# Output product of the recurrence: split weights and split gated values; result in four stores

### What does this kernel compute?

```python
def rglru_mixer(h, w_in, conv_w, conv_b, w_gates, b_gates, lru_lambda, w_out):
    u = h @ w_in                                  # 1024 -> 2 * 1280
    y_br = gelu(u[..., :1280])
    xc = conv4(u[..., 1280:]) + conv_b
    r, i = sigmoid(gates of xc)                   # 5 blocks of 256
    a = exp(-8 * r * softplus(-lru_lambda))
    hs = scan(a, sqrt(1 - a * a) * (i * xc))      # over the 256 tokens
    return (hs * y_br) @ w_out                    # 1280 -> 1024

x = x + g_m * mix                                 # then RMS norm, modulation, SwiGLU, ...
...
return h_res + rmsnorm_2(f, n_ffn_post)           # the result, 256 x 1024
```

### Which lines change?

The stage lru_out is no longer plain. Its weights are split by `make_high` and `make_low`, its moving operand is a new pair `XGh`, `XGl` (in the places of `YB` and `XC`): ACT copies each gated tile to `XGh`, DVE subtracts to `XGl` (`gated_low`), and PE waits for `xc_lo`. The order of this new work in lru_y is written out by hand, by `GATED_AT` and in `beside`. lru_gates gets 8 modulation tiles for 6 and lru_y 6 for 8. At the end, tile 5 goes from PE and ACT to DVE, and the result leaves in four stores of two tiles.

```diff
+GATED_AT = {7: range(4), 8: range(4, 8), 9: (8, 9)}
...
-          Phase("lru_gates", "gates", 10, "XC", (4,), mods=6, plain=True, **seq),
-          Phase("lru_y", "act", 10, "HX", mods=8, plain=True, **seq),
-          Phase("lru_out", "resid", 8, "XC", (5, 5), norm="ffn0", mods=8, plain=True, **seq),
+          Phase("lru_gates", "gates", 10, "XC", (4,), mods=8, plain=True, **seq),
+          Phase("lru_y", "act", 10, "HX", mods=6, plain=True, **seq),
+          Phase("lru_out", "resid", 8, "XG", (5, 5), norm="ffn0", mods=8, **seq),
...
+        XGh, XGl = tiles("xc_hi", [P, LT, SEQ], 10, F32R), tiles("xc_lo", [P, LT, SEQ], 0, F32R)
...
-            for k in range(DT8):
-                if k < 6:
-                    sp.wait_ge(side["x_out"], k + 1)
-                else:
-                    sp.wait_ge(x_new, 8 * x_no["fpost1"] + k - 5)
-                sp.dma_start(out[:, k, :], X[:, k, META:]).then_inc(stored, 16)
-            sp.wait_ge(stored, 16 * DT8)
+            for k, copied, added in ((0, 2, 0), (2, 4, 0), (4, 5, 1), (6, 5, 3)):
+                sp.wait_ge(side["x_out"], copied)
+                if added:
+                    sp.wait_ge(x_new, 8 * x_no["fpost1"] + added)
+                sp.dma_start(out[:, k:k + 2, :], X[:, k:k + 2, META:]).then_inc(stored, 16)
+            sp.wait_ge(stored, 16 * 4)
...
 def last_x():
-                for j in range(3):
-                    pe.matmul(B[1 + j][:, :], ident, X[:, 2 * j:2 * j + 2, META:], start=True, stop=False)
-                for j in range(3):
-                    pe.wait_ge(side["x_part"], 2 * j + 2)
-                    pe.matmul(B[1 + j][:, :], ident, S8[:, 2 * j:2 * j + 2, META:], start=False, stop=True)                        .then_inc(side["x_sum"], 1)
+                groups = ((B[1][:, :], 0, 2), (B[2][:, :], 2, 4), (B[3][:, 0:SEQ], 4, 5))
+                for b, k, n in groups:
+                    pe.matmul(b, ident, X[:, k:n, META:], start=True, stop=False)
+                for b, k, n in groups:
+                    pe.wait_ge(side["x_part"], n)
+                    pe.matmul(b, ident, S8[:, k:n, META:], start=False, stop=True).then_inc(side["x_sum"], 1)
...
-            run("lru_out", (side["lru_y32"], 0))
+            run("lru_out", (side["xc_lo"], 0))
...
 ScalarE, recurrence_beside
+                act.wait_ge(side["bias_out"], 16)
                 for t in range(LT):
                     act.wait_ge(bank_free[p.bank[t]], p.use[t] + 1)
                     act.activation(YB[:, t, :], YB[:, t, :], ACT.Gelu_apprx_tanh).then_inc(side["lru_gelu"], 1)
-                run(name)
+                    for k in GATED_AT.get(t, ()):
+                        act.wait_ge(side["lru_y32"], k + 1)
+                        act.copy(XGh[:, k, :], XC[:, k, :]).then_inc(side["xc_hi"], 1)
+                    make_high(p.seq[t].g + HI_AHEAD)
...
-            for k in range(6):
+            for k in range(5):
                 act.wait_ge(side["x_sum"], k // 2 + 1)
                 act.copy(X[:, k, META:], B[1 + k // 2][...]).then_inc(side["x_out"], 1)
...
 VectorE, cut() of tile()
-                    if not (p.spare and x is p.seq[0]):
+                    if not (p.spare and x is p.seq[0]) and p.name != "lru_y":
                         make_low(dve, x.g + LO_AHEAD)
...
+                def gated_low(t):
+                    dve.wait_ge(side["xc_hi"], t + 1)
+                    low(XGl[:, t, :], XC[:, t, :], XGh[:, t, :]).then_inc(side["xc_lo"], 1)
...
                     if c == 6:
                         scan(LT - 1)
-                    for t in {7: range(4), 8: range(4, 8), 9: (8, 9)}.get(c, ()):
+                    for t in GATED_AT.get(c, ()):
                         gated(t)
+                    for t in GATED_AT.get(c - 1, ()):
+                        gated_low(t)
+                    for i in {7: (0, 1), 8: (2, 3), 9: (4,)}.get(c, ()):
+                        make_low(dve, by["lru_out"].seq[i].g)
+                    if c == LT - 1:
+                        for t in GATED_AT[c]:
+                            gated_low(t)
...
-            for k in range(DT8):
-                ins = tt(S8[:, k, META:], M[:, k, META:], RSTD[:, 0:SEQ], ALU.mult)
...
+            for k in range(5):
+                rooted(k).then_inc(side["x_part"], 1)
+            own.mark(rooted(5))
+            own.mark(rooted(6))
+            own.wait(back=1)
+            added(5)
+            own.mark(rooted(7))
+            own.wait(back=1)
+            added(6)
+            own.wait()
+            added(7)
```

More of the change, by code:

```diff
@@ L367, in two_layer_pair @@
             "c_wide", "x_norm", "x_in", "x_shift", "x_part", "x_sum", "x_out", "gate_tanh", "gate_in", "gate_a", "gate_m2", "gate_sqrt",
-            "lru_gelu", "lru_y32",
+            "lru_gelu", "lru_y32", "xc_hi", "xc_lo",
             "bias_cols", "bias_edge", "bias_sum", "bias_row", "bias_out", "att_s", "att_max", "att_exp", "att_p", "att_t", "att_pt",
@@ L393, in two_layer_pair @@
         raw_buf = {p.raw_of: p.raw_rhs for p in ph if p.raw}
-        rhs_of = {"H": (Hh, Hl), "XC": (XC,), "HX": (HX,), "F": (Fh, Fl), "Y": (Yh, Yl), "M": (Mh, Ml),
+        rhs_of = {"H": (Hh, Hl), "XC": (XC,), "XG": (XGh, XGl), "HX": (HX,), "F": (Fh, Fl), "Y": (Yh, Yl), "M": (Mh, Ml),
                   "RA": (RAh, RAl), "RB": (RBh, RBl), "B": (YBh, YBl), "R": (YRh, YRl)}
@@ L587, in group @@
                         pe.wait_ge(bank_free[p.bank[x.t]], p.use[x.t])
-                off = 0 if p.rhs == "XC" else p.off
+                off = 0 if p.rhs == "XG" else p.off
                 merge = p.kind in ("merge", "merge_split")
@@ L1053, in tile @@
                 if not x.final:
-                    cut()
-                    return
-                if p.name == "lru_y":
                     cut()
@@ L1471, in _ @@
             recurrence_beside("lru_y")
-            act.wait_ge(side["bias_out"], 16)
             run("lru_out")
@@ L2253, in _, with rooted, added @@
             dve.wait_ge(rstd_ready, stat_no["fpost1"] + 1)
-            for k in range(DT8):
-                ins = tt(S8[:, k, META:], M[:, k, META:], RSTD[:, 0:SEQ], ALU.mult)
[L2256 to L2261, removed]
-                tt(X[:, k, META:], X[:, k, META:], S8[:, k, META:], ALU.add).then_inc(x_new, 1)
+            def rooted(k):
+                return tt(S8[:, k, META:], M[:, k, META:], RSTD[:, 0:SEQ], ALU.mult)
+            def added(k):
+                tt(X[:, k, META:], X[:, k, META:], S8[:, k, META:], ALU.add).then_inc(x_new, 1)
+            for k in range(5):
[9 more added lines that the diff above has]
+            added(7)
 def chunks(w, kb=8):
```

### What does the profiler show before the change?

The page is one execution under the profiler, slowest core; times in us unless marked ns, Lnnn a source line. Parts: engine busy times, 40 slices in busy tenths (PEclk is TensorE's granted clock), DMA queues, the critical chain, the costliest instruction groups (busy, mean ns, idle before and its releaser), DMA issues.

```text
span 2192.5 us, 40749 instructions
## 1 busy us (share of the span) xinstructions
PE 2181.1 (99%) x17034; PEld 2124.6 (97%) x17034; DVE 1538.7 (70%) x2566; ACT 1164.2 (53%) x1949; POOL 2.1 (0%) x6
## 2 busy tenths in 40 slices
PE   9999999999999999999999999999999999999999
PEld 7899999999999999999999999999999999999998
DVE  7879987775577679746656765595979556657663
ACT  3644535554544667446644644554766456546443
POOL 0000000000000000000000000000000000000000
PEclk9999999999999999999999999999999999999999
DMA  9879995376655654544455555565654534455563
GB/s 348 327 256 392 385 355 212 130 235 224 181 182 173 195 168 146 162 133 146 124 164 174 163 173 164 154 203 183 196 164 153 174 125 128 154 181 179 187 174 115
DMA packets 123048, 426.75 MB, mean 195 GB/s; under 512 B 14513, under 2 KB 19057, under 8 KB 122226
## 3 DMA queue, kind: packets, MB, share of 16 engines
q1 hardware_dynamic: 122866, 424.14, 58.3%
HBM read 421.43 MB, written 2.66 MB: 193 GB/s over the span
## 4 chain that ended last, share of the span: by engine, by line
PE 93%; DVE 4%; ACT 2%; DMA 1%; issue 0%; SPq 0%; ACTq 0%
PE stream L516 26%; PE stream L518 26%; PE stream L517 26%; PE stream L532 6%; PE side L736 2%; PE side L743 1%; DVE w_lo L427 1%; DMA mod_raw_first<-in_mod_w 1%; PE side L665 1%; PE side L877 0%; PE side L532 0%; PE stream L523 0%; PE stream L524 0%; PE stream L528 0%; PE side L528 0%
## 5 line engine op out<-in xcount | busy, mean ns | idle before, releaser
L516 PE MATMUL stream<-h_hi,w_hi 128*128 128x272 f32 (+1 forms) x3264 | 941.2, 288 | 0.7 <-DVE h_lo L1810 0.5
L518 PE MATMUL stream<-h_hi,w_lo 128*128 128x272 f32 (+1 forms) x3264 | 931.7, 285 | 0.0
L517 PE MATMUL stream<-h_lo,w_hi 128*128 128x272 f32 (+1 forms) x3264 | 929.4, 285 | 0.0
L427 DVE TENSOR_TENSOR w_lo<-raw,w_hi 128x1024 fp32r<-128x1024 f32 (+1 forms) x640 | 766.8, 1205 | 149.6 <-ACT w_hi L1032 148.5
L1032 ACT CAST w_hi<-raw 128x1024 fp32r<-128x1024 f32 (+1 forms) x640 | 652.3, 1034 | 250.9 <-DMA raw<-in_ffn_down 89.2
L516 PEld LDWEIGHTS stream<-h_hi,w_hi 128*128 128x128 f32 x3264 | 615.4, 189 | 4.8 <-DVE h_lo L1810 1.6
L518 PEld LDWEIGHTS stream<-h_hi,w_lo 128*128 128x128 f32 x3264 | 615.7, 189 | 0.0
L517 PEld LDWEIGHTS stream<-h_lo,w_hi 128*128 128x128 f32 x3264 | 614.4, 188 | 0.5
L516 PE MATMUL stream<-f_hi,w_hi 128*128 128x256 f32 (+1 forms) x704 | 198.9, 283 | 0.0
L518 PE MATMUL stream<-f_hi,w_lo 128*128 128x256 f32 (+1 forms) x704 | 198.6, 282 | 0.0
L517 PE MATMUL stream<-f_lo,w_hi 128*128 128x256 f32 (+1 forms) x704 | 198.1, 281 | 0.0
(11 more groups left out here) (408 smaller groups left out, 3062.8 us busy)
## 6 DMA issues: line engine op xcount, KB each, us to landing
raw<-in_ffn_up SPq DMA_DIRECT2D x176, 512.0 KB, 3.7
mod_raw<-in_mod_w SPq DMA_DIRECT2D x96, 512.0 KB, 5.7
raw<-in_ffn_down SPq DMA_DIRECT2D x64, 512.0 KB, 3.7
raw<-in_a_cx SPq DMA_DIRECT2D x32, 512.0 KB, 3.9
raw<-in_up_a SPq DMA_DIRECT2D x32, 512.0 KB, 3.5
raw<-in_up_b SPq DMA_DIRECT2D x32, 512.0 KB, 3.5
raw<-in_b_kq SPq DMA_DIRECT2D x32, 512.0 KB, 3.5
raw<-in_up_c SPq DMA_DIRECT2D x32, 512.0 KB, 3.5
```

Of the source, the lines that this page charges most:

```text
L427: eng.tensor_tensor(w_lo[:, x.slot, 0:x.kb * P], raw[:, x.slot, 0:x.kb * P], w_hi[:, x.slot, 0:x.kb * P].bitcast(F32), ALU.subtract).then_ ...
L516: pe.matmul(ps, w_hi[:, x.slot, W], rhs[0][:, k, off:off + n], start=first, stop=False)
L517: pe.matmul(ps, w_hi[:, x.slot, W], rhs[1][:, k, off:off + n], start=False, stop=False)
L518: return pe.matmul(ps, w_lo[:, x.slot, W], rhs[0][:, k, off:off + n], start=False, stop=last)
```

### What were the times without the change?

| | |
|---|---|
| median of 3 runs | 2194.86 us (2194.63 to 2195.39) |
| profiled execution, its own time | 2194.4 us |
| its span | 2192.5 us |
| granted TensorE clock | 1.00 in every slice |
| PE busy | 2181.1 us, 17034 matmul instructions |
| DVE busy | 1538.7 us |
| ACT busy | 1164.2 us |
| DMA | 426.75 MB, mean 195 GB/s |

### What was expected?

PE leads over the whole kernel, but DVE becomes the bound from lru_y to the last H tile. 2194.4 + 5.0 (this stretch) - 1.0 (the end) = 2198.4, median 0.46 above, so 2198.8 us; range 2193.5 to 2202.5.

### What happened to the run time?

The edit hardly moved the run time (+0.25%).

| | before | after |
|---|---|---|
| median | 2194.86 us (13 runs, 2194.16 to 2195.90) | 2200.44 us (13 runs, 2198.61 to 2201.33) |
| ratio | | 1.0025 (95%: 1.0017 to 1.0032) |
| profiled execution, its own time | 2194.4 us | 2198.92 us |
| its span | 2192.5 us | 2197.1 us |

The account below looks back on a forecast made before the run.

Parts of the forecast that it names:

- slower: Whole kernel: a time above 2199.2 us, over 0.2% slower than before; chance 0.40.
- Products on PE: lru_out: a split product takes 0.354 us for 0.429, so PE could save 6.0 us over 80 products.
- Work on DVE: lru_y to the last H tile: occupied time rises from 63.5 to 76.4 us, making DVE the bound.
- DVE's start: lru_gates: two added modulation tiles make DVE start lru_y at about 81.5 instead of 80.14 us, 1.4 later.
- Chunks 7 to 9: End of lru_y: DVE starts chunk 7 at 104.7 us; PE gets split values at 111.9 and 117.0.
- Waits of DVE: lru_y to last H tile: 4.1 us waiting for ACT and data, plus 0.3 of short waits.
- PE's waits in lru_out: Start of lru_out: PE idles for about 7.4 us in two pieces, 3.7 us each.
- The clock: PE's idle pieces at lru_out: nothing charged; half rate for up to 20 products priced as a rival.
- The end: Last tiles and stores: four stores and tile 5 on DVE give -1.0 us, bounds 0 and -1.6.
- PE held up again: lru_out, chunks 37 to 41 in SP's queue: 3 to 5 us more, 2201 to 2204; chance 0.20.
- PE's saving survives: lru_out and end: PE's -6.0 and the end's -1.0 us both hold, 2187.8 us; chance 0.05.
- The signs: Observations named for right (pace, two PE gaps, busy DVE, last H 162.7, stores) or wrong (including clock below 1.00).

Follow-up runs that it names:

- e3: Changed kernel with dummy float32 matmuls on PE in its three waits, so its clock need not fall: 2199.78 us, ratio 1.0026.
- e4: Changed kernel without the 16 subtractions of lru_out's weights, the third product repeating the first one's operands: 2194.06 us, ratio 1.0000.
- e1: Kernel before with only the new end (tile 5 on DVE, four stores of two tiles): 2193.68 us, ratio 0.9996.
- e5: Changed kernel with modulation tiles spread as before (6 in lru_gates, 8 in lru_y): 2200.19 us, ratio 1.0024.
- e10: Changed kernel with lru_out's 16 weight subtractions on GpSimd, modulation tiles moved, weights rounded earlier, weight loads issued first: 2205.99 us, ratio 1.0052.
- e2: Changed kernel with the old end, so the split alone: 2201.02 us, ratio 1.0029.
- e11: Changed kernel splitting only blocks 5 to 9 of lru_out, blocks 0 to 4 left plain: 2191.79 us, ratio 0.9990.
- e7: Changed kernel with the modulation tiles of chunks 31 to 33 issued one weight load later on SP: 2198.14 us, ratio 1.0015.
- e12: Changed kernel splitting only blocks 5 to 9, two lru_out modulation tiles moved to ffn_up0, three modulation loads issued later: 2190.95 us, ratio 0.9985.
- e8: Changed kernel with two lru_out modulation tiles moved to ffn_up0 and three modulation loads issued one weight load later: 2197.78 us, ratio 1.0010.
- e9: Changed kernel with the 16 subtractions of lru_out's weights on GpSimd, nothing else moved: 2205.68 us, ratio 1.0050.

### Why was the prediction right, and where its terms were off?

The forecast was 2198.8 us, 0.18% above before; the result is 2200.44, 0.25%, inside the range and just past the 0.2% that it called measurable. By its own classes that is "slower", to which it gave 0.40, and not "within", to which it gave 0.55. Its mechanism, DVE as the bound from lru_y to H and the loss kept to the end, is what the trace shows, what e3 and e4 bear out, and what the constant 2024 us say in ten of twelve kernels. One reading of before was too strong: at the last H tile PE waits 0.2 us for DVE there, so the two chains met and PE, without any other wait from 80 us on, led. That the number came so near owes something to errors that cancel, as the steps show:

- **Products on PE**: 0.354 us forecast, 0.350 measured at the full clock. The saving existed and was worth nothing, since DVE led.
- **Work on DVE**: 0.74 us for a 640 wide subtraction, 0.34 for a 256 wide one, 76.4 us occupied; measured 0.74, 0.34 (ten in 3.4 us: four take 1.34, from 111.16 to 112.50) and 76.39.
- **DVE's start**: 81.5 forecast, 81.17 in this execution. Up to there after and all experiments but e1, e5 and e10 do the same, and their starts lie from 80.7 to 82.1 us. In before such a spread is harmless: e1 starts at 80.7, 0.6 later than before, and ends H at the same time (157.8), because DVE idles 14.1 us on the way. In after it goes through to the end: after, e2 and e3, with the same work on DVE, start at 81.2, 81.5 and 82.1 and end H 82.2, 82.5 and 82.1 us later. That is how I read the wider spread of after's runs (2.7 us for 1.7) and the part of the miss that is not in this trace: the profiled execution, 2198.92, is 0.5 from the 2198.4 of the sum, and the median is 1.5 above it. Three executions are few, and that reading was not tested by itself.
- **Chunks 7 to 9**: chunk 7 at 104.7, the first split value for PE at 111.9, the fifth at 117.0, chunk 9 done at 119.3; measured 104.35, 111.72, 116.59 and 119.61.
- **Waits of DVE**: the mis-sized term. With the short pauses it was 4.1 + 0.3 = 4.4 us; measured 82.19 - 76.39 = 5.8. Some 1.2 us of that are pauses of under 0.13 us between instructions, for 0.3; before has about 1 of them, so they could have been read there. The waits are 4.6: for `w_hi` 2.5 (0.4, 1.06 and 1.02) where 0.8 + 1.1 were counted, the others as forecast. The wait not counted is the third, for chunk 38. Against this stand a start 0.3 us earlier and the 0.4 us by which the forecast had raised its own sum (162.3 to 162.7). So the last H tile came 0.7 us later than forecast. The forecast's tail was short as well: from the second weight of ffn_up0 to the last H tile it has 14.8 us, before has 17.15 (140.57 to 157.72) and after 16.5 (146.83 to 163.36).
- **PE's waits in lru_out**: two forecast, 3.7 us each, three found. The second is 2.02 us, mostly because the four products before it ran at half the clock and took 2.85 us for the 1.4 counted. The third, 2.41 us before tile 4, waits for DVE's read of tile 0 (`x_res`, 131.25 us), which the forecast passed over when it said that DVE is 5 us behind. DVE never waits for PE in this stretch, so it cost nothing.
- **The clock**: "I therefore charge nothing": right by the price in after (e3 finds none above the spread), wrong by the reason. The clock fell to half twice. The row of before that I leaned on, a full clock for 4 us behind PE's last product, is no evidence for what a following product would get: in after too the row from 110 to 111.5 says 1.00 while PE idles, and the clock is at half from the first products on; in e11 it is 0.50 from 2187.7 to 2189.7 us, 2.3 us and more behind PE's last product. The rival's "up to 20 products" at half rate had no row behind it; some nine were.
- **The end**: -1.0 forecast, -0.80 measured. Copies 0.43 us earlier (2191.38 - 2187.64 = 3.74 for 4.17) and the last store issued 1.6 earlier (6.26 for 7.86 behind the last sum) are as forecast; a store of 256 KB lands after up to 2.7 us instead of 2.0, at a DMA share of 1.04 from 2194 to 2195 us.
- **The rivals**: "PE held up again" named chunk 38 landing later than 128 us as its point; it landed at 128.3 and cost DVE 1.0 us. In all this was a matter of 2.1 us in SP's queue (e7), no case of its own. "PE's saving survives" would have needed what only e4 does, and e4 does not reach 2187.8 either: 2194.06.
- **The signs**: of those named for being right, the pace, the first gap, the last H tile and the four stores came; the second gap did not, nor did DVE work without idle time from 104 to 160 us (3.8 us of waits). Of those for being wrong, one came, a clock below 1.00. It belongs to the step on the clock and does not touch the mechanism; DVE's idle time, 5.8 us, stayed just under the 6 named.

### What carries over to other kernels?

A cheaper form of product that must be prepared elsewhere is to be priced on the engine that prepares it, over the stretch where that engine sets the time, and not by the share of the whole kernel. Where the preparation does not fit, prepare only what is read late: with the same new end, half of the split won 3.8 us (e12) where the whole of it lost 5.6. To find the engine that leads, look for the one that waits for nothing: in e4 DVE had the longer list of waits and PE led. An engine's idle time is also what absorbs a late start; with less of it, later starts of DVE showed in the last H tile.

### What did the runs show of the hardware?

- The granted clock of PE was at half behind idle pieces of 3.63 and of 2.41 us (after), but full behind one of 2.58 us (e4). In an idle stretch the record can say either: 1.00 in after (110 to 111.5 us), 0.50 in e8 (110.2 to 111.9).
- GpSimd takes 1.6 to 2.4 us for a subtraction of 128 x 640 (median 1.71; DVE 0.74), and while it works a DVE operation with two inputs in SBUF takes up to five times as long (6.7 us for four against 1.35). A copy of DVE from PSUM beside it kept its 0.41 us (e9, 115.72 us).
- Four stores of 256 KB, 0.6 us apart, land after 2.2 to 2.7 us; eight of 128 KB, 0.48 apart, after 2.0.
